# First loads on two queues, first kv slab in halves, vb ahead of out_0, C around zs, a finer wait at ac, the sample's tiles strewn in T

## The chip, the cores and the metric

The kernel runs on the 8 cores of one Trainium2 chip as one program without communication between the cores. The time is the device time of the slowest core in microseconds (us), the median over several executions.

## The reference, cut to what matters

D = 1024, 1024 prompt tokens, 8 sample tokens (one for each core), 256 memory tokens, feed-forward width 4096, all float32. The prompt starts from an empty state; each sample token has its own state C, n, m, its own pool buffer and its own memory keys and values (the caches). The function returns both outputs and all new states.

```python
# one layer: h = rmsnorm(x); proj = h @ w_in (pool | q k v o | input/forget gates | memory queries | 3 branch gates)
y_pool  = pool_mix(u, ...)                                  # causal means over 2, 4, 8, 16 tokens, per-group linear
hm, C, n, m = mlstm_chunkwise(q, k, v, ig, lf, C0, n0, m0)   # 4 heads, matrix memory, running-max stabiliser
y_mlstm = (o_gate * hm).reshape(B, T, MLSTM_WIDTH)
y_x     = memory_attention(xq, mk, mv)                       # 4 heads into 256 memory tokens
merged  = gates[:, :, 0] * (y_pool @ w_br_pool) + gates[:, :, 1] * (y_mlstm @ w_br_mlstm) + gates[:, :, 2] * (y_x @ w_br_xattn)
x = x + rmsnorm(merged @ w_out, g_post_mix)
h2 = rmsnorm(x, g_pre_mlp)
x = x + rmsnorm(square(relu(h2 @ w_ff1)) @ w_ff2, g_post_mlp)
```

## The kernel before

**Tiling.** Each core owns 128 prompt tokens (16 of every block of 128) and one sample token, so that a feature-major tile has N = 130 columns: 128 own tokens, the sample's and a pad. Weights come as slabs of 128 x 1024 float32 (512 KB) from `w_stream`; a ring of 9 (`RING`) in SBUF holds them. SP issues the load of slab n once TensorE has finished slab n - 9. 176 slabs come from the stream, two (`w_own`, for C) from the core's own array.

**Units.** `unit_order` (L47) writes the order of the work out by hand as a list of units, each with its slabs: 2 for a unit of projections, 1 for X and T, 8 for f2. TensorE walks the list; ScalarE, VectorE and GpSimd walk the same list, each doing what its branch for the unit's kind says. A unit's results stand in one of 4 PSUM slots (2 banks each); a unit may start when the slot of the unit four places before it is free (`s_free`, L632 waits). The units that the change touches:

- `no`: sum of squares of the own tokens (8 matmuls of `sq_own` with ones, L636), whose root gives `r_own`. `q` 0 and 1 multiply `x_g` (the tokens times the gain) and are scaled afterwards; later units read `hn`, the normed tokens.
- `kv` 0 to 3: keys and values of the 256 memory tokens. Their slabs are split: ScalarE copies a slab to `slab_hi` in fp32r (L893), VectorE writes the rest over it as `slab_lo` (L1109), and TensorE multiplies hi (L607, 512 columns: hi and lo of the memory) and lo (L608, 256 columns). All of `mem_hl` (8 copies on ScalarE at L907, 8 differences on VectorE at L1106) must be there. `nm` sums `mem_sq`, the squares of the memory (ScalarE L1038), which GpSimd has added up (L480, L482).
- `tr` and `ac`: the gates' rows. VectorE makes `row_b`, `row_a`, `row_m` by scans over 1024 positions on 5 partitions and `row_w` (L1344 to L1348); `ac` transposes all four back in 32 matmuls (L775).
- `T` 0 to 7: the context, one slab each. 24 matmuls of decreasing width (512 to 64 columns, L795 to L797) go to bank 0 and 16 (L607, L608) to bank 1.
- The sample's attention into its caches stands between the T units: `ds` after T 1 (scores, 8 matmuls of 2 columns with `ck`, L716), `dt` after T 2 (transpose, soft maximum), `dp` after T 4, `do` after T 5 (values, 8 matmuls with `cv`, L732). The caches `ck` and `cv`, 512 KB each, are loaded by ScalarE's queue after unit `g` 10 (L1050, L1051), and `ds` waits for both.
- `m` 0 to 3 and `out` 0 to 3 (merge and w_out), then `vb` (L834: the sample's values broadcast to all partitions, 2 matmuls of 512 columns), `zs` (L844, L847: sum of squares of `out`), `C` (16 matmuls of `state_f` with the own slabs: the prompt's state), then `f1` 0 to 15. VectorE turns `zs` into `x1_g`, which f1 reads (L1437 to L1444; the trace calls the tile `x_g`); then, in its branch for `C`, it copies `c_out` (L1151), scales it (L1424) and adds to `state_t` from the slot of `vb` in 8 instructions (L1106), after GpSimd has multiplied `state_t` by the decay in its branches for `x` 3 and `m` 0 to 2 (L593).
- `f2` and `fs`: the last sum of squares, after which VectorE scales and adds `w_f` in two halves (L1468, L1469), each stored by SP (L461).

SP's first loads, in order: `vec`, `x_own` (2), slabs 0 and 1, `mem` (2), slabs 4, 2, 3, 5 to 8, `x_halo`. Slabs 0 and 1 are q 0's, 2 and 3 q 1's, 4 and 5 kv 0's.

## Time and profile before

| | us |
|---|---|
| median of 3 executions | 452.9 |
| lowest, highest | 451.66, 464.65 |
| the profiled execution, its own time | 451.65 |
| its span on core 2, the slowest | 450.1 |
| spans of the 8 cores | 443.6 to 450.1 |
| TensorE busy on core 2 | 425.7 (95%) |

The page and, where nothing else is said, every answer are those of core 2. Between the span of the slowest core and the execution's own time lie 1.55 us. "Granted clock" is the TensorE clock as a share of 2.4 GHz; it has two levels, 1.2 and 2.4 GHz, and a number between 0.5 and 1 is a mean over a stretch. A float32 matmul shows as two passes, each with its weight load. The matmul names of lines are those of helpers: L617 is every plain float32 tile.

### The profile page before, as it was taken

The page shows a single profiled execution, that of the slowest core. Times are in us where ns is not written, and L with a number is a line of the kernel's source. Part 1 is how long each engine was busy: PE and PEld are TensorE (multiplying, and loading weights), DVE is VectorE, ACT ScalarE, POOL GpSimd, SP SyncE. Part 2 cuts the span into 40 slices and gives each one's busy share as a digit, 9 for nine tenths or more (in the row PEclk, how much of TensorE's full clock was granted, in tenths as well). Part 3 has the DMA queues.
Part 4 walks back from the last instruction along what each step waited for, and adds up shares of the span by engine and source line. Part 5 has one row for each costly group of instructions (what it writes and reads, how often), then busy time and mean ns, then how long its engine had stood idle before and what let it go on. Part 6 is the DMA issues. An engine that isn't in the chain of part 4 may idle for free.

```text
span 450.1 us, 9333 instructions; the slowest of 8 cores (443.6 to 450.1 us)
## 1 busy us (share of the span) xinstructions
PE 425.7 (95%) x3432; PEld 415.5 (92%) x3432; DVE 187.2 (42%) x381; ACT 117.4 (26%) x231; POOL 67.2 (15%) x67
## 2 busy tenths in 40 slices
PE   4699999989999999999999999999889999999993
PEld 3598999989999989999999999999789999999993
DVE  1686686599953628632207224211722222000003
ACT  2655005475444216672113000004200000000010
POOL 0130762100000040440003000441320000000000
PEclk9799999999999989988999999999989999999998
DMA  7999998762584757992225887889649888898831
GB/s 170 342 302 287 325 288 250 226 156 94 150 258 141 244 158 196 240 312 77 93 95 185 286 277 219 280 292 302 209 159 295 303 281 288 296 300 294 283 147 47
DMA packets 30726, 102.94 MB, mean 229 GB/s; under 512 B 5724, under 2 KB 5852, under 8 KB 30300
## 3 DMA queue, kind: packets, MB, share of 16 engines
q1 hardware_dynamic: 30396, 101.31, 71.2%
q10 hardware_dynamic: 288, 1.05, 0.8%
q8 instruction: 29, 0.48, 0.5%
q14 instruction: 13, 0.11, 0.1%
HBM read 99.51 MB, written 2.83 MB: 227 GB/s over the span
## 4 chain that ended last, share of the span: by engine, by line
PE 81%; DVE 6%; DMA 6%; issue 3%; ACT 2%; SPq 1%; DVEq 0%; POOL 0%; ACTq 0%; POOLq 0%
PE psum L617 38%; PE psum L871 13%; PE psum L607 5%; DMA cv<-cv 3%; PE psum L708 3%; DMA slab_raw<-w_stream 3%; PE psum L754 3%; PE psum L755 3%; PE psum L756 3%; PE psum L608 2%; PE psum L795 2%; PE psum L796 2%; PE psum L797 2%; DVE state_t L1106 1%; PE psum L810 1%
## 5 line engine op out<-in xcount | busy, mean ns | idle before, releaser
L617 PE MATMUL psum<-x_g,slab_raw 128*128 128x130 f32 x576 | 70.0, 285 | 7.7 <-DMA slab_raw<-w_stream 4.5
L617 PEld LDWEIGHTS psum<-x_g,slab_raw 128*128 128x128 f32 x576 | 69.2, 201 | 8.2 <-issue 8.2
L617 PE MATMUL psum<-hn,slab_raw 128*128 128x130 f32 x640 | 74.8, 279 | 0.0
L617 PEld LDWEIGHTS psum<-hn,slab_raw 128*128 128x128 f32 x640 | 74.1, 194 | 0.6 <-issue 0.5
L871 PE MATMUL psum<-f,slab_raw 128*128 128x130 f32 x512 | 57.5, 275 | 0.0
L871 PEld LDWEIGHTS psum<-f,slab_raw 128*128 128x128 f32 x512 | 57.4, 190 | 0.0
L1109 DVE TENSOR_TENSOR slab_lo<-slab_raw,slab_hi 128x1024 fp32r<-128x1024 f32 x24 | 30.2, 1268 | 11.1 <-ACT slab_hi L893 5.8
L893 ACT ACTIVATE slab_hi<-slab_raw 128x1024 fp32r<-128x1024 f32 x24 | 25.2, 1055 | 8.1 <-DMA slab_raw<-w_stream 8.1
L754 PE MATMUL psum<-key_hl,slab_hi 128*128 128x256 f32 (+6 forms) x88 | 27.1, 308 | 0.0
L755 PE MATMUL psum<-key_hl,slab_hi 128*128 128x256 f32 (+6 forms) x88 | 27.1, 308 | 0.0
L756 PE MATMUL psum<-key_hl,slab_lo 128*128 128x256 f32 (+6 forms) x88 | 27.0, 307 | 0.0
L1151 DVE COPY f_t<-psum 128x260 f32<-128x260 f32 x16 | 6.8, 428 | 41.2 <-PE psum L617 41.2
L607 PE MATMUL psum<-mem_hl,slab_hi 128*128 128x512 f32 x64 | 22.9, 399 | 0.0
L795 PE MATMUL psum<-score_hi,slab_hi 128*128 128x512 f32 (+3 forms) x64 | 21.3, 333 | 0.0
L796 PE MATMUL psum<-score_lo,slab_hi 128*128 128x512 f32 (+3 forms) x64 | 21.3, 333 | 0.0
L797 PE MATMUL psum<-score_hi,slab_lo 128*128 128x512 f32 (+3 forms) x64 | 21.2, 331 | 0.0
L1151 DVE COPY w_f<-psum 128x260 f32<-128x260 f32 x3 | 1.3, 429 | 41.1 <-PE psum L871 41.1
L608 PE MATMUL psum<-mem_hl,slab_lo 128*128 128x256 f32 x64 | 18.1, 283 | 0.0
L940 ACT ACTIVATE w_sq<-w_f 128x260 f32<-128x260 f32 x3 | 1.3, 419 | 62.6 <-DVE w_f L1151 62.6
L1372 DVE TENSOR_TENSOR state_f<-psum,half 128x130 f32<-128x130 f32 x8 | 2.4, 294 | 36.0 <-ACT half L988 36.0
L754 PEld LDWEIGHTS psum<-key_hl,slab_hi 128*128 128x128 f32 x88 | 16.6, 189 | 0.3
L755 PEld LDWEIGHTS psum<-key_hl,slab_hi 128*128 128x128 f32 x88 | 16.6, 189 | 0.2
(306 smaller groups left out, 697.1 us busy)
## 6 DMA issues: line engine op xcount, KB each, us to landing
slab_raw<-w_stream SPq DMA_DIRECT2D x176, 512.0 KB, 5.2
mem<-mem SPq DMA_DIRECT2D x2, 512.0 KB, 11.4
o_kv<-kv_t SPq DMA_DIRECT2D x1, 1024.0 KB
state_t<-state_t SPq DMA_DIRECT2D x1, 1024.0 KB, 8.7
slab_raw<-w_own SPq DMA_DIRECT2D x2, 512.0 KB, 4.9
o_C_s<-state_t SPq DMA_DIRECT2D x1, 1024.0 KB
gv_raw<-gv SPq DMA_DIRECT2D x1, 552.0 KB, 18.1
x_own<-x_own SPq DMA_DIRECT2D x2, 260.0 KB, 5.1
```

What stands on the lines that cost most here:

```text
L607: pe.matmul(out[:, 0:2 * width], hi(n, c), moving, start=first, stop=False)
L608: return pe.matmul(out[:, 0:width], lo(n, c), moving[:, 0, :], start=False, stop=last)
L617: last = pe.matmul(bank(u, e)[:, 0:width], b["slab_raw"][:, n % RING, P * c:P * c + P], moving(k), start=k == 0, stop=k == blocks - 1)
L754: pe.matmul(out, hi(n, k), key_hi, start=first, stop=False)
L755: pe.matmul(out, hi(n, k), key_lo, start=False, stop=False)
L756: last = pe.matmul(out, lo(n, k), key_hi, start=False, stop=end)
L795: pe.matmul(out, hi(n, s), b["score_hi"][:, cols], start=first, stop=False)
L796: pe.matmul(out, hi(n, s), b["score_lo"][:, cols], start=False, stop=False)
L797: pe.matmul(out, lo(n, s), b["score_hi"][:, cols], start=False, stop=end)
L871: last = pe.matmul(bank(u, e)[:, 0:N], b["slab_raw"][:, m % RING, P * k:P * k + P], b["f"][:, KD * c + k, :], start=c == 0 and k == 0, sto ...
L893: act.activation(b["slab_hi"][:, i % HI_RING, :], b["slab_raw"][:, n % RING, :], ACT.Copy).then_inc(s_hi, 1)
L1109: dve.tensor_tensor(out, full, high.bitcast(F32), ALU.subtract).then_inc(sem_, 1)
```

## The change

1. **First loads.** ScalarE's queue now issues `vec` and slab 0 before its first wait; SP issues `x_own` (2), slabs 1 and 2, `mem` (2), then 3 to 8 and the halo. The order on ScalarE, whose rows are what it executes at the start, was:

```order
L948 ACTIVATE idle<-eps 128x1
L951 ACTIVATE sq_own<-x_own 128x520 x2
L945 ACTIVATE std_own<-psum,eps 128x130
L907 ACTIVATE mem_hl<-mem,vec 128x256 x8
L893 ACTIVATE slab_hi<-slab_raw 128x1024
L1038 ACTIVATE mem_sq<-mem 128x1024 x2
L893 ACTIVATE slab_hi<-slab_raw 128x1024 x4
```

and is now:

```order
L966 DMA vec<-vecs 128x44
L967 DMA slab_raw<-w_stream 128x1024
L969 ACTIVATE idle<-eps 128x1
L972 ACTIVATE sq_own<-x_own 128x520 x2
L964 ACTIVATE std_own<-psum,eps 128x130
L926 ACTIVATE mem_hl<-mem,vec 128x256 x8
L983 ACTIVATE mem_sq<-mem 128x1024 x2
L909 ACTIVATE slab_hi<-slab_raw 128x512
L910 ACTIVATE slab_hi<-slab_raw 128x512
L912 ACTIVATE slab_hi<-slab_raw 128x1024 x4
```

   Two loads stand ahead of everything, the squares of the memory stand ahead of the first split, and that split is in two halves.

2. **First kv slab in halves; additions on VectorE.** VectorE writes `slab_lo` of that slab in two halves too, and TensorE starts on the first. The additions of `mem_sq` and `halo_sq` move from GpSimd to VectorE, `hn` is made right after `r_own`, and `nm` comes after `kv` 1.
3. **ac.** TensorE transposes `row_b`, `row_a`, `row_m` as soon as `row_m` is there (new semaphore `s_row_m`) and waits for `row_w` only before its 8.
4. **The sample in T.** The units `ds` and `do` are gone. Each of the 8 score matmuls stands ahead of one block of T 1, and each of the 8 value matmuls ahead of one block of T 6, into free columns of bank 1. T 1 waits for both caches before its first block. TensorE, before, at the end of T 1 (its last matmuls, `ds`, and the first ones of T 2):

```order
L607 MATMUL psum<-wv_hl,slab_hi 128x260
L608 MATMUL psum<-wv_hl,slab_lo 128x130
L716 MATMUL psum<-xq_f,ck 128x2 x8
L795 MATMUL psum<-score_hi,slab_hi 128x512
L796 MATMUL psum<-score_lo,slab_hi 128x512
L797 MATMUL psum<-score_hi,slab_lo 128x512
```

and now at the start of T 1 (the last matmuls of T 0, then its first blocks):

```order
L602 MATMUL psum<-wv_hl,slab_hi 128x260
L603 MATMUL psum<-wv_hl,slab_lo 128x130
L634 MATMUL psum<-xq_f,ck 128x2
L806 MATMUL psum<-score_hi,slab_hi 128x512
L807 MATMUL psum<-score_lo,slab_hi 128x512
L808 MATMUL psum<-score_hi,slab_lo 128x512
L634 MATMUL psum<-xq_f,ck 128x2
L806 MATMUL psum<-score_hi,slab_hi 128x448
L807 MATMUL psum<-score_lo,slab_hi 128x448
L808 MATMUL psum<-score_hi,slab_lo 128x448
```

   The first matmul that reads a cache, and the wait ahead of it, moved from behind T 1 to ahead of it. The loads of the caches stay behind `g` 10 on ScalarE's queue.

5. **vb, zs, C.** `vb` stands ahead of `out` 0, and VectorE adds to `state_t` in its branch for `vb`. The first 4 matmuls of `C` stand ahead of `zs`. `c_out` is one instruction, from PSUM. TensorE from the last `m` to f1, before:

```order
L617 MATMUL psum<-y_f,slab_raw 128x130 x64
L617 MATMUL psum<-merged,slab_raw 128x130 x64
L834 MATMUL psum<-v_diag,ones 128x512 x2
L844 MATMUL psum<-z_sum,ones 128x130 x2
L847 MATMUL psum<-z_sq,ones 128x130 x2
L617 MATMUL psum<-state_f,slab_raw 128x130 x16
```

and now:

```order
L612 MATMUL psum<-y_f,slab_raw 128x130 x64
L846 MATMUL psum<-v_diag,ones 128x512 x2
L612 MATMUL psum<-merged,slab_raw 128x130 x64
L629 MATMUL psum<-state_f,slab_raw 128x130 x4
L859 MATMUL psum<-z_sum,ones 128x130 x2
L862 MATMUL psum<-z_sq,ones 128x130 x2
L629 MATMUL psum<-state_f,slab_raw 128x130 x12
```

   `vb` moved ahead of the four `out` units, and 4 of C's 16 matmuls moved ahead of `zs`. f1 1 now takes the slot of `out` 3 and no longer that of `vb`.

6. **The end.** `w_f` is finished and stored in parts of 5 and 3 of its 8 blocks (`Y_PARTS`), where they were 4 and 4.

```diff
@@ unit_order
-    units = [("no",), ("q", 0), ("q", 1), ("kv", 0), ("nm",), ("kv", 1), ("kv", 2), ...
+    units = [("no",), ("q", 0), ("q", 1), ("kv", 0), ("kv", 1), ("nm",), ("kv", 2), ...
-    sample = {1: [("ds",)], 2: [("dt",)], 3: [("db",)], 4: [("dp",)], 5: [("do",)]}
+    sample = {2: [("dt",)], 3: [("db",)], 4: [("dp",)]}
-    units += [("out", i) for i in range(4)] + [("vb",), ("zs",), ("C",)]
+    units += [("vb",)] + [("out", i) for i in range(4)] + [("zs",), ("C",)]
...
+Y_PARTS = (slice(0, 5), slice(5, 8))
@@ sync
-            slab(0)
             slab(1)
+            slab(2)
...
-            for n in (4, 2, 3, 5, 6, 7, 8):
+            for n in (3, 4, 5, 6, 7, 8):
@@ tensor
+            def state_tile(u, e, n, ks):
+                pe.wait_ge(*loaded(n))
+                for k in ks:
+                    last = pe.matmul(bank(u, e)[:, 0:N], b["slab_raw"][:, n % RING, P * k:P * k + P], b["state_f"][:, k, :], start=k == 0, stop=k == KD - 1)
+                return last
+            def sample_scores(u, at):
+                m, h = at // HEADS, at % HEADS
+                pe.matmul(bank(u, 1)[:, 400 + 2 * at:402 + 2 * at], b["ck"][:, h, P * m:P * (m + 1)], b["xq_f"][:, h, DEC:N], start=True, stop=True)
...
-                    pe.wait_ge(*summed(("tr",)))
-                    for e, row in enumerate(("row_a", "row_w", "row_m", "row_b")):
+                    pe.wait_ge(s_row_m, 1)
+                    for e, row in ((3, "row_b"), (0, "row_a"), (2, "row_m"), (1, "row_w")):
+                        if row == "row_w":
+                            pe.wait_ge(*summed(("tr",)))
...
+                    if name[1] == 1:
+                        pe.wait_ge(s_cache, 32)
+                    elif name[1] == KD - 2:
+                        pe.wait_ge(*summed(("dp",)))
                     for s in range(BLOCKS):
+                        if name[1] == 1:
+                            sample_scores(u, s)
...
                 elif kind == "C":
-                    pe.wait_ge(s_state_g, 1)
-                    for e in range(2):
-                        full_tile(u, e, n + e, lambda k: b["state_f"][:, k, :]).then_inc(s_pe, 1)
+                    state_tile(u, 0, n, range(KD // 2, KD)).then_inc(s_pe, 1)
+                    state_tile(u, 1, n + 1, range(KD)).then_inc(s_pe, 1)
...
                 elif kind == "zs":
+                    pe.wait_ge(s_state_g, 1)
+                    pe.wait_ge(s_free[(u + 1) % SLOTS], (u + 1) // SLOTS)
+                    state_tile(u + 1, 0, SLAB_FIRST[u + 1], range(KD // 2))
@@ scalar
+            act.dma_start(b["vec"][:, :], d["vecs"]).then_inc(s_vec, 16)
+            act.dma_start(b["slab_raw"][:, 0, :], d["w_stream"][0]).then_inc(s_slab[0], 16)
@@ vector
-                    take_pair(u, b["c_out"][:, :, :]).then_inc(free, 1)
-                    dve.wait_ge(*summed(name))
-                    dve.tensor_scalar(b["c_out"][:, :, :], b["c_out"][:, :, :], K_SCALE, None, ALU.mult).then_inc(s_c_out, 1)
-                    vb = AT_UNIT[("vb",)]
+                elif kind == "vb":
+                    dve.wait_ge(*pe_done(name))
                     dve.wait_ge(s_decayed, HEADS)
...
+                elif kind == "C":
+                    dve.tensor_scalar(b["c_out"][:, :, :], both(u)[:, :, 0:N], K_SCALE, None, ALU.mult).then_inc(free, 1)
```

## Rows read from the trace of the kernel before

**Rows 1.** The cores' spans and mean granted clocks: the slowest and a fast one.

```profile
core 2: 450.1 us, clock 0.974
core 3: 444.0 us, clock 0.989
```

**Rows 2.** Page, part 1: busy time, share of the span, instructions.

```profile
PE 425.7 (95%) x3432; PEld 415.5 (92%) x3432; DVE 187.2 (42%) x381; ACT 117.4 (26%) x231; POOL 67.2 (15%) x67
```

**Rows 3.** Waits of TensorE: line, what it waited for, us in total, times, longest.

```profile
PE psum L617 <- DMA slab_raw<-w_stream: 4.5, 1, 4.5
PE psum L617 <- DVE state_t L1106: 2.9, 1, 2.9
PE psum L775 <- DVE row_w L1348: 0.7, 1, 0.7
...
PE psum L617 <- POOL merged L588: 0.4, 1, 0.4
```

**Rows 4.** Windows: stretch, length, busy us (count) by engine, granted clock, DMA share, GB/s.

```profile
18.64:24.82 6.18, 6.17 (x32) 6.18 (x33) 6.01 (x5) 4.12 (x5) 3.81 (x2) 0.56 1.01 317
196.60:207.00 10.40, 10.26 (x55) 9.87 (x55) 2.32 (x10) 3.67 (x7) 0.11 (x1) 0.67 0.63 219
327.82:333.00 5.18, 5.18 (x31) 5.18 (x32) 0.43 (x1) 0.04 (x1) 2.21 (x2) 0.67 0.13 49
```

**Rows 5.** Timeline of the start: start us, us, engine, line, instruction, idle before.

```profile
14.51 3.30 ACT L907 ACTIVATE mem_hl<-mem,vec 128x256 fp32r<-128x256 f32 x8 [3.44 <-DMA mem<-mem]
...
18.64 6.42 PE L617 MATMUL psum<-x_g,slab_raw 128*128 128x130 f32 x32 [4.46 <-DMA slab_raw<-w_stream]
18.66 1.99 ACT L1038 ACTIVATE mem_sq<-mem 128x1024 f32<-128x1024 f32 x2
...
19.44 1.23 DVE L1109 TENSOR_TENSOR slab_lo<-slab_raw,slab_hi 128x1024 fp32r<-128x1024 f32 x1 [0.17 <-DVE r_own L1210]
...
21.87 1.06 ACT L893 ACTIVATE slab_hi<-slab_raw 128x1024 fp32r<-128x1024 f32 x1 [1.23 <-DMA slab_raw<-w_stream]
...
24.82 0.48 PE L607 MATMUL psum<-mem_hl,slab_hi 128*128 128x512 f32 x1
...
30.52 1.02 PE L642 MATMUL psum<-mem_sq,ones 128*128 128x256 f32 x4
```

**Rows 6.** The cache cv by its tile, T 1's first matmul, ds and do.

```profile
L1051 ACTq DMA_DIRECT2D cv<-cv x1: 569/569/569, 182.3 to 182.3; - x1
...
DMA to landing us min/median/max: 14.3/14.3/14.3
...
190.69 0.45 PE L795 MATMUL psum<-score_hi,slab_hi 128*128 128x512 f32 x1
...
196.75 2.31 PE L716 MATMUL psum<-xq_f,ck 128*128 128x2 f32 x16 [0.42 <-DMA cv<-cv]
...
224.63 1.89 PE L732 MATMUL psum<-dec_pt,cv 128*128 128x2 f32 x16
```

**Rows 7.** The same on core 1: the issue of cv, its landing, T 1's start.

```profile
L1051 ACTq DMA_DIRECT2D cv<-cv x1: 2067/2067/2067, 181.6 to 181.6; - x1
...
DMA to landing us min/median/max: 11.4/11.4/11.4
...
189.94 0.45 PE L795 MATMUL psum<-score_hi,slab_hi 128*128 128x512 f32 x1
```

**Rows 8.** Timeline from out 3 to f1 1, core 2.

```profile
314.35 1.88 PE L834 MATMUL psum<-v_diag,ones 128*128 128x512 f32 x4
...
316.97 3.74 PE L617 MATMUL psum<-state_f,slab_raw 128*128 128x130 f32 x32
...
321.13 0.70 DVE L1444 TENSOR_TENSOR x_g<-x_g,x_own_g 128x520 f32<-128x520 f32 x1
...
324.24 3.21 DVE L1106 SCALAR_TENSOR_TENSOR state_t<-psum,dec_n,state_t 128x256 f32<-128x256 f32 x8
...
327.82 3.56 PE L617 MATMUL psum<-x_g,slab_raw 128*128 128x130 f32 x15 [2.93 <-DVE state_t L1106]
```

More of the change, by code:

```diff
@@ L371, in hybrid_layer @@
         s_y_out = sem("y_out")
-        s_c_out = sem("c_out")
         s_m_out = sem("m_out")
@@ L710, in _ @@
                     last.then_inc(s_pe, 1)
-                elif kind == "ds":
-                    pe.wait_ge(s_cache, 32)
-                    for m in range(2):
-                        for h in range(HEADS):
-                            at = 2 * (HEADS * m + h)
-                            last = pe.matmul(bank(u, 0)[:, at:at + 2], b["ck"][:, h, P * m:P * (m + 1)], b["xq_f"][:, h, DEC:N], start=True, stop=True)
-                    last.then_inc(s_pe, 1)
                 elif kind == "dt":
-                    pe.wait_ge(*summed(("ds",)))
+                    pe.wait_ge(s_dec_s, 1)
                     for m in range(2):
@@ L813, in _ @@
                 elif kind in ("p", "x"):
-                    for ready in ((("yp", 0), ("yp", 1)) if kind == "p" else (("xo",), ("do",))):
+                    for ready in ((("yp", 0), ("yp", 1)) if kind == "p" else (("xo",),)):
                         pe.wait_ge(*summed(ready))
+                    if kind == "x":
+                        pe.wait_ge(s_yx_dec, 1)
                     source = b["yp" if kind == "p" else "yx"]
@@ L959, in _ @@
                         high(b["mem_hl"][:, k, 0, :], b["mem"][:, k, :], s_mem_hi, col(V_MEM + k))
+                    for e in range(2):
+                        act.activation(b["mem_sq"][:, 4 * e:4 * e + 4, :], b["mem"][:, 4 * e:4 * e + 4, :], ACT.Square).then_inc(s_mem_sq, 1)
                     continue
                 splits(split_range(done[0], u, AHEAD))
-                if kind not in ("dg", "ac", "dn", "vb", "db", "ds", "dp", "q", "xq", "u", "yp", "p", "x", "m", "v", "C", "out", "f1", "f2"):
+                if kind not in ("dg", "ac", "dn", "vb", "db", "dp", "q", "xq", "u", "yp", "p", "x", "m", "v", "C", "out", "f1", "f2"):
                     act.wait_ge(*pe_done(name))
@@ L1035, in _ @@
                     square_tokens(0)
-                elif name == ("q", 0):
-                    for e in range(2):
-                        act.activation(b["mem_sq"][:, 4 * e:4 * e + 4, :], b["mem"][:, 4 * e:4 * e + 4, :], ACT.Square).then_inc(s_mem_sq, 1)
                 elif name == ("kv", 0):
@@ L1204, in _ @@
                 dve.tensor_tensor(b["x_g"][:, q, :], b["x_own"][:, q, :], gain(V_PRE + 4 * e, 4, N), ALU.mult).then_inc(s_x_g, 1)
+            dve.wait_ge(*summed(("no",)))
+            step(dve.reciprocal(b["r_own"][:, :], b["std_own"][:, :]))
+            for e in range(2):
+                q = slice(4 * e, 4 * e + 4)
+                dve.tensor_tensor(b["hn"][:, q, :], b["x_g"][:, q, :], b["r_own"][:, :].unsqueeze(1).to_broadcast([P, 4, N]), ALU.mult)\
+                   .then_inc(s_hn_row, 1)
+            dve.wait_ge(s_hn_row, 2)
+            dve.tensor_copy(b["hnd"][:, :, :], b["hn"][:, :, OWN:N]).then_inc(s_hnd, 1)
             for k in range(KD):
@@ L1208, in _ @@
                     .then_inc(s_mem_lo, 1)
-            dve.wait_ge(*summed(("no",)))
-            step(dve.reciprocal(b["r_own"][:, :], b["std_own"][:, :]))
             def scale_kv(i):
```

98 lines of the change are left out of this document (56 added, 42 removed).

## The prediction

> **What bounds the kernel now.** I read the cores first. Core 2 is the slowest and its mean granted clock the lower one; core 3, with the same work and a higher clock, ends 6.1 us sooner [rows 1]. So a good part of what separates the cores is the clock of TensorE. The busy times then show TensorE at 95% and nothing else above half [rows 2]: TensorE is the bound, and the time can only fall where it idles, where it runs at 1.2 GHz, or where it does less. Its waits come next. Three of those that the change aims at are 4.5 us for a slab at the start, 2.9 us for `state_t`, 0.7 us for `row_w`; a fourth, for `merged`, is 0.4 us [rows 3]. The windows last: after the wait at the start the granted clock is 0.56 over 6.18 us, behind `ds` 0.67 over 10.4 us, and after the 2.9 us wait 0.67 over 5.18 us [rows 4]. A clock of c over a stretch t in which TensorE is busy loses (1 - c) x t: 2.7, 3.4 and 1.7 us. All of these stretches lie in what the change touches.
>
> **The start, -0.9.** The loads are 512 KB each and I count them after `x_own`. Before, the fourth (`mem`, first half) is there at 14.51, the seventh (slab 2) at 18.64, the ninth (slab 5) at 21.87 [rows 5]: 1.4 us a load, then 1.6. DMA is fully busy (share 1.01) [rows 4], so the change gives the same times to other tensors: slab 2 fourth, at 14.5; the halves of `mem` at 15.9 and 17.3; slab 3 at 18.6; slab 4, the first of kv 0, eighth, at 20.3, where it had been sixth. Now follow kv 0. ScalarE's 8 copies of the memory take 3.30 us [rows 5]: 4 of them end at 17.5, the other 4, from 17.3 on behind them, at 19.2. Then comes `mem_sq` with 1.99 us [rows 5], which stands ahead of the split now: 21.2. Half a split is 0.53 (from 1.06), half a low part 0.62 (from 1.23) [rows 5], with some 0.2 for the hand-over: TensorE can begin kv 0 at 22.5, where it began at 24.82 [rows 5]. That is not yet the gain, because VectorE is late for the second slab. After the second low half (23.1) it copies q 0 (about 0.4, for a quarter of the columns and from PSUM), adds `mem_sq` (1.23 for 128 x 1024 by the low part's row, half of it for the rest: 1.9) and only then makes the low part of slab 5 (1.23): 26.7. Before, the 16 pairs of kv 0 ran from 24.82 to 30.52 [rows 5], 2.85 us a slab, and the second slab began at 27.7. With 0.1 for the semaphore the gain is 0.9. The bounds: 2.3 if only the first slab's start counts (24.82 less 22.5), and 1.5 worse than before if the gaps on TensorE (one for slab 3, one for kv 0, one for slab 5) leave it at 1.2 GHz in the first slabs of kv: 2.85 more for one slab, less the 1.3 it would have waited anyway.
>
> The use of two queues I cost at nothing. The row shows the engines that move the data fully busy [rows 4], whatever queue the loads come from. The Trainium skill says, in "DMA: Bandwidth & Descriptors", section "Issuing engines are not separate DMA queues", that loads issued from several engines run on the same 16 DMA engines and interleave, and save only the time to initiate them; by that rule slab 0 beside `x_own` brings nothing forward and the term stays -0.9, and without it one would take about one load's 1.4 us more off. The trace agrees in so far as the engines have no share left to give.
>
> **ac, -0.7.** TensorE waits 0.7 us for `row_w` [rows 3]. `row_m` is there earlier by the time that `row_w` takes, 24 of the 32 transposes cover it, and the whole wait goes. Everything behind it moves with it. Between 0 and 1.0.
>
> **The sample strewn in T, -0.8.** `ds` is busy for 2.31 us, `do` for 1.89, each 16 passes of 2 columns, and `ds` waited 0.42 for the cache [rows 6]. That wait goes (-0.4), or rather moves, below. A pass of 2 columns is all weight load. Strewn, each load still stands between two others on the same port, so I price both sets at what `do` costs: -0.4. The bounds are 0, and -4.2 if wide matmuls hide all of them.
>
> **The new wait at T 1, +5.9.** This is the term that decides. T 1 must now find both caches in SBUF before its first block. `cv` is issued at 182.30 and lands 14.3 us later, at 196.6; T 1 began at 190.69 [rows 6]. Before, T 1 itself covered these 5.9 us, and `ds` behind it was late by only 0.42. Nothing covers them now: TensorE works in order, the T units hang on it, and VectorE and ScalarE wait for its results. The cache loads stay behind `g` 10, and whatever brings T 1 forward brings them forward too. It is no matter of this core: on core 1 `cv` is issued at 181.6, lands 11.4 us later, at 193.0, and T 1 began at 189.94 [rows 7], 3.1 us. The bounds on the slowest core are 3.1 and 5.9 plus the 2.9 us by which the two landings differ. I take core 2's own.
>
> **The clock at T, -0.7.** The slow stretch behind `ds` cost 3.4 us [rows 4]. With no `ds` it has lost its place, but an idle TensorE of 4.5 us at the start was followed by 2.7 us lost and one of 2.9 by 1.7 [rows 3, 4]. A wait of 5.9 is nearest to the first: +2.7 against -3.4. Between +3.4 (both stretches stay) and -1.7.
>
> **vb, zs and C, -2.2, and the clock behind, -1.7.** f1 1 waited 2.93 us because its slot was that of `vb`, which VectorE empties by 3.21 us of additions that start only at 324.24 [rows 8]. Now they stand before `out` 0 (GpSimd's last decay, which they need, is in its branch for `m` 2, a unit sooner) and run beside `out` 0; f1 1 takes the slot of `out` 3. What is late next is `x1_g`. `vb` (1.88) [rows 8] now stands ahead of the `out` units, where it covers the 0.4 us for `merged` [rows 3] and delays them by 1.5. From the end of `out` 3 (314.35) to the second half of `x1_g` it takes 7.5 us (321.83) [rows 8]: through `vb`, `zs`, a root, a reciprocal, four products and sums. Without `vb`, but with 8 of C's 32 passes (0.94 of 3.74) [rows 8], `zs` ends 0.9 earlier; ScalarE's table load may hold that back a little, and I take 0.75. C's other 24 passes (2.8) no longer fill the chain, so TensorE waits about 1.2 us in two pieces ahead of f1 0's halves. In all 2.93 + 0.4 + 0.75 - 1.88 = 2.2. Between 1.5 and 2.9. With the 2.9 us wait goes the slow clock behind it, 1.7 us [rows 4]; two gaps of 0.6 are like none that was followed by one. Between 0 and 1.7.
>
> **The rest, 0.** `c_out` in one instruction is off the path. At the end VectorE's four instructions have the same sum in parts of 5 and 3 as in 4 and 4; only the last store is a quarter smaller.
>
> **Sum.** -0.9 - 0.7 - 0.8 + 5.9 - 0.7 - 2.2 - 1.7 = -1.1. The profiled execution took 451.65, span 450.1; its own time becomes 450.5. The median was 452.9, so this is 0.5% below it. A measurement of this kernel tells about 2% from no change.
>
> **Rivals.**
> - *The caches are there in time.* For it: loads on ScalarE's queue share the engines with SP's, and TensorE, ready sooner, might meet them in another order; core 1's landing was 2.9 us quicker than core 2's [rows 6, 7]. Against it: even that would leave 3.1 us, and nothing in the change issues them sooner. The 5.9 and the 2.7 of clock go: 441.9.
> - *The caches land later still: slower than before.* At T 1 nothing hides `cv` any more, so each microsecond of lateness counts in full on the slowest core, while before it counted only beyond 5.9. From 2.4 us later than in this trace on, the kernel ends above 452.9. With the 2.9 us that separate the two cores' landings [rows 6, 7] and a clock that costs 3.4 as it did behind `ds` [rows 4] instead of 2.7: 450.5 + 2.9 + 0.7 = 454.1.
> - *The reordered start does not do what it says.* kv 0 begins earlier, but at 1.2 GHz, or VectorE's added work makes the low parts late. For it: three gaps instead of one, and 1.9 us of additions ahead of slab 5 on VectorE. The term is 0 to +1.5 in place of -0.9: 451.4 to 452.9, in the middle 452.2.
>
> **How the numbers follow.** The forecast 0.55, the caches in time 0.10, the caches later 0.15, the start 0.20. The range reaches down to 443.5, most of the way to the first rival, and up to 455, just past the second. Faster by over 2% means below 443.8: nearly all of the first rival, 0.09. Slower by over 2% means above 462, which needs both bad cases at their ends: 0.03. Within 2%: 0.88.
>
> **What would show it.** On every core a wait of TensorE for the cache of 3 to 6 us at the first block of T 1, with a lower granted clock behind it; kv 0 beginning near 22.5 and a short wait for `slab_lo` in it; no wait for `row_w`; no wait of f1 1 for `state_t`, but two short ones for `x1_g`, and full clock from f1 1 on. The forecast is wrong if TensorE does not wait at T 1, or if the time is under 443.5 or over 455.

## The result and the profile after

The changed kernel is slower: 1.0132 of the time before, 95% interval [1.0105, 1.0159], about +6 us: less than 2%, but clear of no change. The forecast was 450.5 us with 443.5 to 455 as its range; the profiled execution took 457.85. (Of its six executions four had cores at a mean clock near 0.91, with a median over all of 471.7 us; the ratios leave such executions out on both sides, and a run with hardly any other has none.)

The cores after; three of the eight are as fast as I had forecast for the slowest:

```profile
core 1: 448.1 us, clock 0.989
core 2: 456.3 us, clock 0.970
...
core 5: 449.1 us, clock 0.986
core 6: 448.7 us, clock 0.986
```

Core 2 is again the slowest (450.1 in [rows 1]), with 1.55 us between span and execution as before. I read everything on it. TensorE is busy for 3.5 us more than in [rows 2], with the same number of instructions. That is a lower clock, not more work:

```profile
PE 429.2 (94%) x3432; PEld 417.7 (92%) x3432; DVE 189.2 (41%) x385; ACT 117.0 (26%) x232; POOL 60.9 (13%) x63
```

TensorE's waits (line, what it waited for, us, times, longest), to be held against [rows 3]:

```profile
PE psum L634 <- DMA cv<-cv: 5.0, 1, 5.0
PE psum L602 <- DVE slab_lo L1130: 3.0, 2, 1.9
PE psum L612 <- DVE x_g L1487: 1.0, 2, 0.7
PE psum L685 <- DVE xq_f L1185: 0.9, 1, 0.9
PE psum L692 <- DVE probs L1315: 0.9, 1, 0.9
PE psum L778 <- DVE row_w L1389: 0.6, 1, 0.6
```

The wait for the slab is down to 0.2 us and that for `state_t` is gone, as meant. The one for the cache came, near the forecast 5.9 (3.6 to 5.0 over the eight cores). The one for `row_w` did not go. Three others are new or larger: `slab_lo`, `xq_f`, and `probs`.

**At T 1.** TensorE's timeline: the wait, the first strewn pair and block, and the first block of T 2:

```profile
197.50 0.56 PE L634 MATMUL psum<-xq_f,ck 128*128 128x2 f32 x2 [4.95 <-DMA cv<-cv]
197.92 0.77 PE L806 MATMUL psum<-score_hi,slab_hi 128*128 128x512 f32 x1
...
211.11 0.73 PE L806 MATMUL psum<-score_hi,slab_hi 128*128 128x512 f32 x1
```

T 1 takes 13.61 us. The windows (columns as in [rows 4]) say why: the granted clock is 0.50, the 1.2 GHz level, all through T 1 and into T 2.

```profile
197.50:211.11 13.61, 13.61 (x56) 13.19 (x57) 0.00 (x0) 0.42 (x1) 0.96 (x6) 0.50 0.46 146
211.11:214.50 3.39, 3.39 (x12) 2.97 (x12) 0.51 (x3) 2.64 (x5) 0.00 (x0) 0.53 0.45 155
```

By the prediction's own formula that loses 6.8 + 1.6 = 8.4 us, where `ds` had lost 3.4 [rows 4] and I had forecast 2.7. Cores 0, 3, 4 and 7 show the same, 14 to 17 us at 0.50. Cores 1, 5 and 6 were at 0.50 for 3 to 7 us only, and they are the three fast ones above.

**The start.** Timeline from kv 0's first matmul on: TensorE begins at 21.82, where it began at 24.82 [rows 5]; VectorE adds the memory's squares and makes the low parts of the next two slabs.

```profile
21.82 0.47 PE L602 MATMUL psum<-mem_hl,slab_hi 128*128 128x512 f32 x1 [1.93 <-DVE slab_lo L1130]
...
22.53 1.22 DVE L1167 TENSOR_TENSOR mem_sq<-mem_sq 128x1024 f32<-128x1024 f32 x1
...
23.85 0.69 DVE L1169 TENSOR_TENSOR mem_sq<-mem_sq 128x512 f32<-128x512 f32 x1
...
24.46 2.35 DVE L1130 TENSOR_TENSOR slab_lo<-slab_raw,slab_hi 128x1024 fp32r<-128x1024 f32 x2
...
25.96 0.63 PE L602 MATMUL psum<-mem_hl,slab_hi 128*128 128x512 f32 x1
```

The last row is the ninth pair, the second slab of kv 0: 25.96 without a wait, against some 26.8 in the forecast and 27.7 before. So up to here the start gains 1.7 us, although the granted clock is 0.66 over the first slab (21.82 to 25.96), where it was 1.00 before: the slow stretch behind the wait at the start moved from q into kv 0. But the first matmul of k 0 is at 89.30 (before: 87.51). The chain of work that ended last tells where the time went. In this stretch it runs through VectorE and GpSimd (start us, us, what):

```profile
41.12 1.76 DVE mem_r L1291
...
43.65 0.68 DVE kv_t L1255
44.34 1.14 DVE slab_lo L1130
...
46.79 0.96 DVE halo_r L1297
47.91 1.24 DVE hnm L1300
49.18 0.09 issue
49.28 3.40 POOL win_a L496
```

Before, VectorE normed the halo 1.8 us sooner. TensorE's sum for it (unit `nh`) was no earlier then; it was 1.5 us later. The two rows of `halo_sq` are before and after, the row of `hnm` is before:

```profile
42.62 0.61 PE L642 MATMUL psum<-halo_sq,ones 128*128 128x128 f32 x4
...
41.15 0.61 PE L657 MATMUL psum<-halo_sq,ones 128*128 128x128 f32 x4
...
46.10 1.22 DVE L1257 TENSOR_TENSOR hnm<-hnm,halo_r 128x1024 f32<-128x1024 f32 x1 [0.17 <-DVE halo_r L1254]
```

So it is VectorE that is late: it has the reciprocal `mem_r` and the scalings of `kv_t` to do first. From there on the chain goes through the pool windows and VectorE's pool means, which `xq` and the softmax stand behind in VectorE's queue. TensorE pays with `xq_f` and `probs` of the list above. On all eight cores, before and after, the first matmul of k 0 comes 40.0 us behind the start of the first pool window (47.47 and 87.51 before, 49.28 and 89.30 after), so what delays that window delays k 0 by as much.

**ac.** TensorE and VectorE at the place:

```profile
158.70 0.55 PE L671 MATMUL psum<-gate_w,hnd 128*2 128x10 f32 x16
...
158.90 0.74 DVE L1389 TENSOR_SCALAR row_w<-row_a,row_m 5x1024 f32<-5x1024 f32 x1
...
159.90 0.63 PE L778 MATMUL psum<-ident,row_b 5*128 5x5 f32 x8 [0.65 <-DVE row_w L1389]
```

The transposes of `row_b`, which need only `row_m`, still begin behind `row_w`.

**out to f1.** As forecast, and to be held against [rows 8]: no wait for `merged`, the additions beside `out` 0, two short waits for `x_g`, none of f1 1.

```profile
311.97 14.49 PE L612 MATMUL psum<-merged,slab_raw 128*128 128x130 f32 x128
...
312.32 3.23 DVE L1127 SCALAR_TENSOR_TENSOR state_t<-psum,dec_n,state_t 128x256 f32<-128x256 f32 x8 [1.23 <-PE psum L846]
...
331.68 1.13 PE L612 MATMUL psum<-x_g,slab_raw 128*128 128x130 f32 x8 [0.74 <-DVE x_g L1487]
...
333.10 4.16 PE L612 MATMUL psum<-x_g,slab_raw 128*128 128x130 f32 x35 [0.28 <-DVE x_g L1487]
```

The theory at this point: T 1's wait costs what it was forecast to cost, but strewing 2-column matmuls directly behind it keeps the clock at 1.2 GHz two to five times as long; the start gives back more than it gains, through VectorE. The rivals: the strewing itself is dear anywhere; the wait alone makes the long slow stretch; the start is worth its 0.9.

### The profile page after: what moved, and what is told of

The parts are those of the page before. It is cut to its first block, busy times and chain, and to the rows that moved or that the text cites. A ratio compares the mean times of both kernels' runs of the same rounds, so it can differ in the third digit from the quotient of the medians.

```text
span 456.3 us, 9334 instructions; the slowest of 8 cores (448.1 to 456.3 us)
## 1 busy us (share of the span) xinstructions
PE 429.2 (94%) x3432; PEld 417.7 (92%) x3432; DVE 189.2 (41%) x385; ACT 117.0 (26%) x232; POOL 60.9 (13%) x63
## 4 chain that ended last, share of the span: by engine, by line
PE 74%; DVE 10%; DMA 7%; ACT 3%; issue 3%; SPq 2%; POOL 1%; DVEq 0%; ACTq 0%; POOLq 0%
PE psum L612 34%; PE psum L886 13%; PE psum L723 3%; DMA cv<-cv 3%; PE psum L755 3%; PE psum L756 3%; PE psum L757 3%; PE psum L806 3%; DMA slab_raw<-w_stream 3%; PE psum L602 2%; PE psum L807 2%; PE psum L808 2%; SPq L436 2%; DMA x_own<-x_own 2%; DVE pool_mean L1192 2%
## 5 line engine op out<-in xcount | busy, mean ns | idle before, releaser
L612 PE MATMUL psum<-x_g,slab_raw 128*128 128x130 f32 x576 | 66.3, 277 | 1.3 <-DVE x_g L1487 1.0
L612 PEld LDWEIGHTS psum<-x_g,slab_raw 128*128 128x128 f32 x576 | 65.7, 192 | 1.8 <-issue 1.8
L1130 DVE TENSOR_TENSOR slab_lo<-slab_raw,slab_hi 128x1024 fp32r<-128x1024 f32 (+1 forms) x25 | 30.2, 1223 | 14.5 <-ACT slab_hi L912 7.8
L602 PE MATMUL psum<-mem_hl,slab_hi 128*128 128x512 f32 x64 | 24.5, 419 | 3.0 <-DVE slab_lo L1130 3.0
L912 ACT ACTIVATE slab_hi<-slab_raw 128x1024 fp32r<-128x1024 f32 x23 | 24.1, 1053 | 7.2 <-PE psum L657 4.0
L806 PE MATMUL psum<-score_hi,slab_hi 128*128 128x512 f32 (+3 forms) x64 | 23.5, 367 | 0.0
L602 PEld LDWEIGHTS psum<-mem_hl,slab_hi 128*128 128x128 f32 x64 | 12.8, 200 | 6.4 <-issue 3.5
L602 PE MATMUL psum<-wv_hl,slab_hi 128*128 128x260 f32 x64 | 17.5, 361 | 0.0
L755 PEld LDWEIGHTS psum<-key_hl,slab_hi 128*128 128x128 f32 x88 | 16.6, 189 | 0.3
```

Of the source, the lines that this page charges most:

```text
L602: pe.matmul(out[:, 0:2 * width], hi(n, c), moving, start=first, stop=False)
L612: last = pe.matmul(bank(u, e)[:, 0:width], b["slab_raw"][:, n % RING, P * c:P * c + P], moving(k), start=k == 0, stop=k == blocks - 1)
L755: pe.matmul(out, hi(n, k), key_hi, start=first, stop=False)
L806: pe.matmul(out, hi(n, s), b["score_hi"][:, cols], start=first, stop=False)
L912: act.activation(b["slab_hi"][:, i % HI_RING, :], b["slab_raw"][:, n % RING, :], ACT.Copy).then_inc(s_hi, 1)
L1130: dve.tensor_tensor(out, full, high.bitcast(F32), ALU.subtract).then_inc(sem_, 1)
```

## The experiments

All are ratios to the kernel before on the same chip, with 95% intervals. All compute the whole reference.

### The wait and the strewing apart

`e1_units`: `ds` and `do` are units again, the rest of the change stays.

```diff
-    sample = {2: [("dt",)], 3: [("db",)], 4: [("dp",)]}
+    sample = {1: [("ds",)], 2: [("dt",)], 3: [("db",)], 4: [("dp",)], 5: [("do",)]}
...
```

> The changed kernel with the sample's scores and values back in units of their own (ds behind T 1, do behind T 5), all else kept. Theory S (the wait for the caches ahead of T 1 and the slow clock behind it are what made the change slower): the 5.0 us wait goes, and of some 8 us lost to the clock about 5; with 457.8 for the changed kernel this one takes 447 to 449, below the kernel before. Rival R (the reordered start and the rest cost most, the wait would be won back in another place): 454 to 457, still slower than before.

Measured: **0.9942** [0.9919, 0.9964]. Without the strewn sample and its early wait the change is a gain. The edit takes out both at once, so it can't tell them apart; the next one can.

`e2_wait_only`: the same, but T 1 still waits for both caches.

```diff
                 elif kind == "T":
+                    if name[1] == 1:
+                        pe.wait_ge(s_cache, 32)
```

> As e1_units, but T 1 still waits for both caches ahead of its first block; nothing is strewn, ds is a unit behind T 1. Theory S1 (the wait alone takes the clock down and it stays down for 13 to 17 us): 456 to 458, as the changed kernel. Theory S2 (the wait costs its 4 to 5 us, and the long slow stretch comes from the 2-column matmuls strewn among the blocks, at 1.2 GHz): 452 to 454, the slow stretch 3 to 7 us long.

Measured: **1.0044** [1.0017, 1.0070]. The wait is worth 1.0% (4.6 us), clock included, and the rest of the way to 1.0132 (0.9%, 4.0 us) belongs to the strewing. The windows of core 3, the slowest, behind a wait of 5.5 us, show the slow clock for some 6 us and then T 1's remainder at nearly full speed. Over the eight cores the stretch at 0.50 lasts from nothing (core 6) to 7 us (cores 2 and 3):

```profile
199.53:205.50 5.97, 5.97 (x21) 5.55 (x21) 0.00 (x0) 0.00 (x0) 0.55 (x5) 0.50 0.92 323
205.50:209.57 4.07, 4.07 (x38) 4.07 (x37) 0.29 (x1) 1.48 (x3) 0.00 (x0) 0.99 0.15 36
```

`e7_early_load`: the changed kernel, whole, with the caches loaded behind `g` 5 and not `g` 10; their buffers are reserved from the stage before.

```diff
-                elif name == ("g", 10):
+                elif name == ("g", 5):

-    ("ck", [P, HEADS, MEM], F32, CTX, CTX), ("cv", [P, 2, 512], F32, CTX, CTX),
+    ("ck", [P, HEADS, MEM], F32, DECAY, CTX), ("cv", [P, 2, 512], F32, DECAY, CTX),
```

> The changed kernel, whole, but ScalarE issues the loads of both caches behind g 5 in place of g 10 (some 28 us earlier, their buffers reserved that long). Theory S: no wait at T 1, full clock there, and since nothing else differs the time is that of e1_units, 447 to 449. Theory V (2-column matmuls strewn among the blocks take the clock down even where nothing waits): the wait goes, but slow stretches stay in T 1 and T 6, 450 to 453.

Measured: **0.9894** [0.987, 0.9919], 2.4% under the changed kernel for one moved pair of loads. No core waits for a cache, and all eight are at the full clock all through the T units. On core 7, the slowest, `cv` is issued at 161.2 and there 9.5 us later; the windows of T 0 and of the strewn T 1 show the full clock:

```profile
L1072 ACTq DMA_DIRECT2D cv<-cv x1: 462/462/462, 161.2 to 161.2; - x1
...
DMA to landing us min/median/max: 9.5/9.5/9.5
```

```profile
190.34:195.90 5.56, 5.56 (x43) 5.38 (x42) 4.21 (x7) 2.39 (x3) 2.20 (x2) 1.00 0.71 252
195.90:203.20 7.30, 7.30 (x59) 7.13 (x58) 2.01 (x3) 5.25 (x5) 5.21 (x10) 1.00 0.64 230
```

The strewn T takes 1.74 us more than the plain one, where `do` as a unit took 1.89 [rows 6]. So the strewing is not dear by itself, nor is it worth much. The price compares two places and not one unit with and without it.

`e13_wait_then_T2`: the wait stays ahead of T 1, the scores are strewn in T 2, the values in T 7.

```diff
                     if name[1] == 1:
                         pe.wait_ge(s_cache, 32)
...
-                        if name[1] == 1:
+                        if name[1] == 2:
                             sample_scores(u, s)
```

> The changed kernel with the wait for both caches kept ahead of T 1, but the score matmuls strewn in T 2 (the value matmuls in T 7, the steps between one place later). The wait of 4 to 5 us at T 1 stays. If it is the strewn matmuls directly behind the wait that keep TensorE's clock at 1.2 GHz, then T 1 is now all wide matmuls, the slow stretch is over after some 5 us as in e2_wait_only, T 2 runs strewn at the full clock, and the time is that of e2 or a little less: 1.002 to 1.005. If the strewn matmuls cost their 4 us wherever a wait of this size stands ahead of them, or the wait alone makes the stretch long, it is 1.011 to 1.014 with a slow stretch of 13 us or more.

Measured: **1.0054** [1.0034, 1.0073]; the changed kernel had 1.0132. All eight cores still wait (3.7 to 6.2 us), and none is at 0.50 for longer than 7 us. Core 7 is the slowest: its wait, then the windows of T 1's slow part, of its rest, and of the strewn T 2:

```profile
202.45 0.77 PE L806 MATMUL psum<-score_hi,slab_hi 128*128 128x512 f32 x1 [5.07 <-DMA cv<-cv]
```

```profile
202.45:206.00 3.55, 3.55 (x11) 3.13 (x12) 0.00 (x0) 0.30 (x1) 0.86 (x5) 0.56 0.99 344
206.00:209.37 3.37, 3.37 (x31) 3.37 (x30) 0.00 (x0) 0.00 (x0) 0.00 (x0) 1.00 0.60 241
209.37:216.64 7.27, 7.27 (x59) 7.10 (x58) 2.24 (x9) 3.84 (x7) 0.00 (x0) 1.00 0.23 72
```

The same strewn matmuls behind the same wait cost 0.8% less with one T unit of wide matmuls between them, and at the full clock T 2 takes 7.27 us, as T 1 did in `e7_early_load` (7.30). The time is a hair above the 1.002 to 1.005 that I had expected and far from the 1.011 to 1.014 of the rivals, so both of them at T, a high price anywhere and the wait alone, are out. In the 16 cores of `e2_wait_only` and `e13_wait_then_T2` none is slow for more than 7 us; in the changed kernel, with the strewn matmuls right behind the wait, five of eight are slow for 14 to 17.

`e8_values_only`: the scores stay in the unit `ds`, only the values are strewn, in T 6.

> The changed kernel with the scores back in the unit ds behind T 1 (so no wait for the caches ahead of T 1) and only the values strewn in T 6. Theory S: as e1_units, 447 to 449. Theory V: a slow stretch in T 6 on most cores, 1.5 to 3 us above e1_units.

Measured: **0.9936** [0.9912, 0.996], as `e1_units`. Strewing the values changes nothing that can be measured, and all eight cores run T 6 at the full clock.

`e4_late` strews the scores in T 3 and the values in T 7, without a wait at T 1.

> The changed kernel with the scores strewn in T 3 in place of T 1 and the values in T 7 in place of T 6 (dt behind T 4, dp behind T 6), so that the caches have landed 5 us and more before they are asked for. Theory S: no wait for a cache, no long slow stretch, 447 to 449 as e1_units. If strewn 2-column matmuls by themselves take the clock down: a stretch at 1.2 GHz in T 3 and T 7 on most cores and 451 to 454.

There is no ratio. The trace still says something. The cache wait was gone and a new one, 1.4 us for `dec_pt`, stood right ahead of the strewn T 7. Core 1, which was at 1.00 up to there: the wait, then a window of what follows 2.5 us later.

```profile
232.01 0.35 PE L638 MATMUL psum<-dec_pt,cv 128*128 128x2 f32 x2 [1.43 <-DVE dec_pt L1358]
```

```profile
234.50:244.30 9.80, 9.80 (x45) 9.76 (x44) 0.00 (x0) 0.18 (x1) 0.00 (x0) 0.50 0.00 0
```

Five of the eight cores are at 0.50 for 10 to 14 us there, two for 3 to 4, one not at all. So the long slow stretch came at another unit and with the other operand, behind a wait of only 1.4 us. In `e13_wait_then_T2`, where the same values are strewn in T 7 and nothing waits there, all cores run it at 1.00.

### Part 5 alone

`e3_vb_alone`: the kernel before with `vb` ahead of `out` 0, C around `zs` and `c_out` in one instruction, and nothing else.

```diff
-    units += [("out", i) for i in range(4)] + [("vb",), ("zs",), ("C",)]
+    units += [("vb",)] + [("out", i) for i in range(4)] + [("zs",), ("C",)]
...
```

> The kernel before with only part 5 of the change (vb ahead of out 0, state_t added there, C around zs, c_out in one instruction). By the prediction's terms -2.2 for the wait and -1.7 for the clock behind it: 447.5 against 451.4, ratio 0.991. Rival (the clock finds another place to fall, two gaps of 0.6 do it too): -2.2 alone, ratio 0.995.

Measured: **0.9899** [0.9875, 0.9922], 4.6 us; the prediction had 2.2 + 1.7 = 3.9. This edit alone is better than the whole change.

### The start

`e5_nm_first`: `e1_units` with `nm` ahead of `kv` 1 again.

```diff
-    units = [("no",), ("q", 0), ("q", 1), ("kv", 0), ("kv", 1), ("nm",), ("kv", 2), ("nh",), ("kv", 3), ("q", 2), ("q", 3)]
+    units = [("no",), ("q", 0), ("q", 1), ("kv", 0), ("nm",), ("kv", 1), ("kv", 2), ("nh",), ("kv", 3), ("q", 2), ("q", 3)]
```

> e1_units with the unit nm ahead of kv 1 again, where it was before the change; the loads, the halves and VectorE's additions stay as changed. Theory P (behind kv 1, nm's reciprocal and scalings of VectorE stand ahead of the halo's scaling, so the pool windows start 1.8 us later and the units xs and k with them): the windows start 1.5 to 2 us earlier than in e1_units, no wait of 0.9 us for xq_f, ratio to before 0.990 instead of 0.994. Theory Q (the late low part of slab 5 is what costs): nm makes no difference, 0.994.

Measured: **0.9904** [0.988, 0.9929], the 0.990 of theory P. The first pool window starts 1.7 us earlier by the median of the eight cores (47.41 for 49.09), as expected; but the wait of 0.9 us for `xq_f`, which was to go, stays on the slowest core. The intervals of this run and of `e1_units` overlap a little, so the time alone does not prove it.

`e6_old_start`: `e1_units` with the whole start of before (loads, splits, additions on GpSimd).

> e1_units with the whole start of the kernel before (one queue, its order of loads, no halves, additions on GpSimd, nm ahead of kv 1); of the change only ac, vb/zs/C and the parts of the end are left. The changed start costs what e1_units (0.9942) has above e3_vb_alone (0.9899), less what ac gains: by theory P 0.989, by the prediction's own term for the start (-0.9) it would be slower than e1_units, 0.996.

Measured: **0.9916** [0.9892, 0.9939]. That is 0.3% under `e1_units`, but the two intervals overlap; it speaks against a gain from the new start and does not yet show a loss.

The four runs `e9` to `e12` have no ratio. Three of their kernels ran again under other labels, below. Their expectations:

> The changed kernel, whole, with the sample's caches loaded right behind g 5 as in e7_early_load, and nm put ahead of kv 1 again as in e5_nm_first. If the strewing costs nothing at the full clock and the order nm, kv 1 is what delays the halo and the first pool window, the two gains add: e7 had 0.9894, e5 was 0.4% under e1, so 0.985 to 0.987 (445.5 to 447 us). If nm's place is worth nothing by itself (k 0 moved by only some tenths of a microsecond in e5), it equals e7: 0.989 to 0.990.

> e9_nm_first_early with the additions of VectorE that join the two halves of the memory's squares moved behind q 1. If VectorE's queue ahead of slab_lo is what makes TensorE wait twice there (3.0 us in the changed kernel), the wait falls to under 1.5 us and the time is 0.2 to 0.4% under e9. If slab_lo waits for the data of its slab instead, wait and time stay as in e9.

> The kernel before with the finer wait at ac alone. The prediction had 0.7 us for it, 0.998. By the trace of the changed kernel, in which 0.6 us of the wait for row_w stays, it is worth 0.1 us: 0.999 to 1.001, and the wait for row_w at 0.5 us or more.

> The changed kernel with the start of before and with the caches loaded early: what is left of the change is the strewn sample, ac, vb ahead of out_0, C around zs and the end. e6, the same with the sample in units, had 0.9916, and e3, vb/zs/C alone, 0.9899. If the new start gives back what it gains (theory: VectorE's queue behind it), this run equals e7 or is under it: 0.986 to 0.990. If the new start is worth its forecast 0.9 us, it is 0.2% above e7: 0.991 to 0.992.

`e10_late_sum` moved VectorE's additions of the memory's squares behind q 1. Its trace answers half of the question: TensorE waits for `slab_lo` once on every core, 0.6 to 1.8 us, where in `e9_nm_first_early` seven of eight cores wait twice, 1.7 to 3.1 us in all. So the additions do delay `slab_lo`. It was not repeated, so what that is worth in time stays open.

`e14_nm_first_again`: the changed kernel with the early load and `nm` first.

> The kernel of e9_nm_first_early once more, whose runs had hardly an execution without a core at a low clock. By the 16 undisturbed core spans of it (441.0 us against 443.7 of e7 and 446.4 to 448.1 of before) nm's place is worth 0.2% on top of the early load: 0.986 to 0.989. If it is worth nothing, 0.989 to 0.991.

Measured: **0.9853** [0.9832, 0.9874].

`e15_old_start_again`: the early load and the start of before.

> The kernel of e12_old_start_early once more: the old start with the caches loaded early, the sample strewn, ac, vb, zs, C and the end kept. If the new start gives back through the later pool window what it gains at kv 0, this is 0.986 to 0.989, under e7's 0.9894 and equal to e14. If the start is worth its forecast 0.9 us, 0.991 to 0.992.

Measured: **0.9837** [0.9817, 0.9857]. Against `e7_early_load` (0.9894, on another chip and against that chip's own before) that is 0.6%, or 2.6 us, for taking the new start out, and these two intervals do not overlap: the new start is a loss. `e14_nm_first_again` stands 0.4% under `e7_early_load` for `nm`'s place alone, with intervals that just touch, and cannot be told from `e15_old_start_again`. TensorE's waits in it, core 2: the long wait for the slab is back, no wait for `xq_f`, and of `slab_lo` 0.2 is left. It is faster all the same.

```profile
PE psum L622 <- DMA slab_raw<-w_stream: 6.3, 1, 6.3
...
PE psum L622 <- DVE x_g L1465: 1.0, 2, 0.7
...
PE psum L783 <- DVE row_w L1367: 0.7, 1, 0.7
...
PE psum L697 <- DVE probs L1293: 0.4, 1, 0.4
PE psum L612 <- DVE slab_lo L1130: 0.2, 1, 0.2
```

The first matmul of kv 0, the start of the first pool window and the first matmul of k 0, each as the median of the eight cores (us); every group of three ran on one chip:

| | kv 0 | window | k 0 |
|---|---|---|---|
| e7, new start | 22.19 | 49.66 | 89.69 |
| e5, new start, `nm` first | 22.21 | 47.41 | 87.45 |
| e6, old start | 24.82 | 47.64 | 87.67 |
| e13, new start | 22.28 | 50.14 | 90.19 |
| e14, new start, `nm` first | 22.37 | 48.22 | 88.27 |
| e15, old start | 24.40 | 48.05 | 88.08 |

The new start brings kv 0 forward by 2.1 to 2.6 us and k 0 back by about 2.0, and in both groups nearly all of the latter is `nm`'s place: with `nm` first k 0 is within 0.2 us of the old start. Single cores scatter by up to 3 us around these medians. The gain of 2 us and more at kv 0 is used up by k 0 even then; at which place is not shown.

### ac

`e16_ac_again`: the kernel before with the finer wait at ac alone.

```diff
-                    pe.wait_ge(*summed(("tr",)))
-                    for e, row in enumerate(("row_a", "row_w", "row_m", "row_b")):
+                    pe.wait_ge(s_row_m, 1)
+                    for e, row in ((3, "row_b"), (0, "row_a"), (2, "row_m"), (1, "row_w")):
+                        if row == "row_w":
+                            pe.wait_ge(*summed(("tr",)))
...
```

> The kernel of e11_ac_alone once more. The wait for row_w stays at 0.5 us or more, 0.999 to 1.001, where the prediction had 0.998 for this part.

Measured: **1.0021** [0.9993, 1.0048]. Nothing. The reason is in the list of units: `ac` is four places behind `tr`, so it takes `tr`'s PSUM slot, and TensorE waits for that slot at the head of every unit. The slot was given back by the instruction that makes `row_w`.

`e17_ac_slot`: the scan that makes `row_m` gives the slot back, and `s_row_m` now tells that `row_w` is there; TensorE waits for it only ahead of `row_w`'s transposes. VectorE's part of the edit, against `e16_ac_again` (the last reader of the slot is `row_a`, one instruction ahead of the scan):

```diff
-                       .then_inc(s_row_m, 1)
-                    dve.wait_ge(s_row_m, 1)
-                    dve.tensor_scalar(b["row_w"][:, :], b["row_a"][:, :], b["row_m"][:, T - 1:T], None, ALU.subtract).then_inc(free, 1)
+                       .then_inc(free, 1)
+                    dve.wait_ge(*summed(name))
+                    dve.tensor_scalar(b["row_w"][:, :], b["row_a"][:, :], b["row_m"][:, T - 1:T], None, ALU.subtract).then_inc(s_row_m, 1)
```

> The kernel before with the finer wait at ac, and with the PSUM slot of tr given back by the scan that makes row_m and no longer by the instruction that makes row_w. ac's own slot is that of tr, four units before it, so in the changed kernel TensorE still waits for row_w at the head of ac, whatever it waits for inside. If that is why the wait of 0.65 us stayed, the wait for row_w goes, TensorE starts ac right behind dg's matmuls, and the time is 0.6 us under before: 0.998 to 0.999. If something else holds ac, the wait stays at 0.6 us and the ratio is 0.999 to 1.002.

Measured: **0.9966** [0.9943, 0.9989]. The wait is gone; the transposes begin right behind `dg`, while `row_w` is still being made:

```profile
158.91 0.55 PE L657 MATMUL psum<-gate_w,hnd 128*2 128x10 f32 x16
159.11 0.74 DVE L1351 TENSOR_SCALAR row_w<-row_a,row_m 5x1024 f32<-5x1024 f32 x1
159.39 0.66 PE L777 MATMUL psum<-ident,row_b 5*128 5x5 f32 x8
```

The point estimate (1.5 us) is above the wait of 0.7 us, which the interval still holds (0.9985). The traces give the size: from k 0's first matmul to T 0's the cores of `e16_ac_again` take 95.9, 97.5 or 100.7 us, and those of `e17_ac_slot` 95.2, 96.8 or 98.5, so 0.7 us less at each level.

`e18_old_start_ac_slot`: `e15_old_start_again` with the same edit.

> The best kernel so far (old start, caches loaded early, sample strewn, vb ahead of out_0, C around zs) with the same change of the slot. By the theory it gains 0.6 us on e15_old_start_again: 0.982 to 0.983 instead of 0.9837, and no wait for row_w. If the slot is not the reason, 0.983 to 0.985 with the wait at 0.7 us.

Measured: **0.9821** [0.9795, 0.9847], 444.3 us against 453.0: the lowest ratio, though the 0.2% to `e15_old_start_again` lie inside both intervals. No core waits for `row_w` in it. It is the change without its start, with the caches loaded early, and with the slot given back in time.

## Why the prediction was wrong

The direction was wrong and the time was outside the range. The books on core 2, whose span went from 450.1 to 456.3:

| term | forecast | measured | from |
|---|---|---|---|
| start | -0.9 | +1.7 at T 0 (with ac) | T 0's first matmul, 185.11 to 186.82 |
| ac | -0.7 | 0 | `e16_ac_again` |
| sample strewn | -0.8 | about -0.7 | below |
| wait at T 1 | +5.9 | +5.0 | the wait |
| clock at T | -0.7 | +5.0 | 8.4 less 3.4 |
| vb, zs, C and the clock behind | -3.9 | -4.6 | `e3_vb_alone`, 0.0101 of 452.9 |
| sum | -1.1 | +6.4 (span: +6.2) | |

The sum closes to 0.2, but it mixes rows of core 2 with one ratio over whole kernels, so a few tenths of each term are not sure.

- **The clock at T, the largest miss and the step that failed.** I took the stretch from "nearest to the first" wait, by the length of the wait alone, and overlooked that the same change puts the narrow matmuls exactly where the clock would have to come back. At the start and behind `state_t`, plain wide work followed the wait. The forecast 2.7 is near what plain work behind the wait costs on the slowest core: 3.0 in `e2_wait_only` (half of 5.97), 0 to 3.4 on the others. With the strewn matmuls it was 8.4. Rows 4 held a hint: the 10.4 us behind `ds` stood behind a wait of only 0.42 us and 16 narrow passes, and they lost more than the stretch behind 4.5 us of waiting. I also took the 3.4 for a property of the kernel. In the same trace only core 2 has that stretch; the other seven run `ds` without a wait and stay at 1.00 behind it. The three cores on which it stayed short end at 448.1 to 449.1, so by my estimate, with 1.55 on top, the kernel would have taken about 450.7 if all cores had been like them. The upper bound, +3.4 for both stretches, was too low (+5.0 measured), since it was made of stretches with other work in them. On the wait itself the Trainium skill says, in "TensorE: Matmul & The Clock Gate", section "HAM oscillation — how this bites in real kernels", that a wait for a DMA between pieces of work lets TensorE fall back, so that the next piece starts slow; the trace agrees, with 0.50 behind 4.95 us.
- **The wait at T 1** was right in place, cause and size. The rival *the caches land later still* did not happen: `cv` landed 13.4 us after its issue, against 14.3.
- **The start.** Up to kv 0 its steps erred on the safe side: kv 0 at 21.82 for 22.5, the low part of slab 5 done at 25.7 for 26.7, the second slab at 25.96. That the first slab would run in part at 1.2 GHz I had only in a bound. The failed step is that I stopped there and let a gain at kv 0 stand for a gain of the kernel. VectorE, 42% busy on average, is the bound between kv 1 and k 0: with `nm` behind kv 1, the reciprocal for the memory and the scalings now stand ahead of the halo, and the first pool window starts 1.8 us later. The additions that moved to VectorE cost next to nothing at k 0: `e5_nm_first` and `e14_nm_first_again` keep them and reach k 0 with the old start. The rival *the reordered start does not do what it says* was right in kind, but it looked at the same spot and capped the loss at 1.5; the experiments say 1.2 (`e6_old_start`, inside its noise) to 2.6 us (`e15_old_start_again`). Of two queues I had expected nothing. The trace fits: `x_own`'s first half was there sooner but its second 0.8 us later (its squares at 8.66, before 7.84).
- **ac.** "The whole wait goes" is the failed step: I read the wait inside the unit and not the one at its head, although the list of units and the rule for slots, both told ahead of the prediction, already say it.
- **The sample.** The gone wait for the cache is -0.4, and the price of the strewn matmuls at the full clock (1.74 against 1.89 for a unit) makes -0.15 for each of the two sets. The sum is -0.7 for the forecast -0.8. It is an estimate from two traces; no run measured this term by itself, and `e8_values_only` shows no difference.
- **vb, zs, C.** What it named came: the two waits of 1.0 us in all (forecast 1.2), no wait for `state_t` or `merged`, a granted clock of 1.00 from f1 on (331.68 to 338.00). By itself it is worth 4.6 us, where the terms make 3.9; the interval of `e3_vb_alone` (3.5 to 5.7 us) holds both.

Two rivals were partly true at once, and my range had each only alone: their extra costs, which stand on different stretches, add up.

Open: what decides on a core whether the strewn T 1 comes back to the full clock early. Core 3 (wait 4.0 us) stayed slow for the whole of T 1, core 1 (4.3) for under 4 us, so it is not the length of the wait. How narrow or how many the matmuls must be is open too: only sets of 8 pairs with 2 columns were tried.

## What to carry to other kernels

Price a wait together with the work that stands right behind it: here 2-column matmuls behind a wait of 1.4 to 5.0 us kept TensorE at 1.2 GHz for 10 to 17 us on ten of sixteen cores (the changed kernel and `e4_late`), where wide ones alone did so on none of sixteen for more than 7 (`e2_wait_only` and `e13_wait_then_T2`). So move either the load or the narrow work away. Before a wait is made finer, list every other wait that the unit passes, the buffer slot at its head above all, and which instruction gives it back. And a gain at the head of a stage counts only if the engine that bounds the next stage, be it idle for half of the kernel, is not given the work that paid for it.

## What the runs showed of the hardware that I had not expected

The same instructions on eight cores, behind waits of 3.6 to 5.0 us, were granted 1.2 GHz for 3 to 7 us on three cores and for 14 to 17 us on five, while TensorE was busy all through; being busy did not bring the full clock back.

The kernel before has another place of this kind, behind the narrow matmuls of `dg` (10 columns) and `ac` (5 columns) and the wait of 0.7 us between them: core 0 is at 0.50 from 158.8 to 165.6 us. The time from k 0 to T 0 follows it: cores 3 and 6 are at 1.00 all through and take 96 us, cores 1, 2 and 5 lose 1.7 us to the clock and take 97.5, and cores 0, 4 and 7 lose 3.4 and take 99.1. The same program with the same waits thus differs by 3 us between cores.

A pair of 2-column passes puts off the wide matmul behind it by 0.13 to 0.20 us at the full clock (195.90 to 196.09 for the first one in `e7_early_load`), and 8 pairs made the unit 1.74 us longer, 0.22 each. A 512 KB cache landed 8.6 to 11.0 us after its issue when loaded behind `g` 5 (the cores of `e7_early_load`), and 11.4 to 14.3 behind `g` 10 (before and after).
